# The first half of the output projection's weights gets room of its own and is split amid the merge gates

## The diff under test

The first half of `w_out` is loaded into room outside the ring (over `y` and part of the room behind it) once the last group of `ornn` is done, ahead of the load of `w_o_mla`; its high parts lie in three quarters at `high_at` and one at `at_qln`. Its split stands beside `gate` 10, 11, 12 and 15 instead of `omla` 3 and 4. The second half goes to slots 1 and 2 instead of 2 and 3, and is split beside the first `mix` group instead of the second. The parts of `merged` and the scratch of the second norm (`xs2`) move to other room. The first expert's w1 and w3 go to slots 0 and 3, w2 to the room outside the ring; w1 is issued right behind the second half of `w_out`, w3 after `omla`, and the rest, as before, after the last `mix` group.

```diff
--- before.py
+++ after.py
@@ -57,8 +57,7 @@
     plan += [("xrnn", 0), ("xrnn", 1), ("qlat", 0), ("kvlat", 0)]
     plan += [("gate", 0)] + [("mod", c) for c in range(4, 9)] + [("gate", 1)] + [("mod", c) for c in range(9, 12)]
     plan += [("uq", 0), ("ukv", 0), ("grnn", 0), ("grnn", 1)]
-    plan += [("ornn", 0), ("ornn", 1), ("gate", 2), ("gate", 3), ("omla", 0)]
-    plan += [("wout", 0), ("wout", 1)]
+    plan += [("ornn", 0), ("ornn", 1), ("gate", 2), ("gate", 3), ("wout", 0), ("omla", 0), ("wout", 1)]
     return plan
 
 
@@ -120,16 +119,17 @@
     plan += spread(("gate", 2), [("ornn", b) for b in (4, 4, 5, 5)])
     plan += spread("hT", [("ornn", b) for b in (6, 6, 7, 7)]) + spread("yatt", [("gate", 8), ("gate", 8), ("gate", 9), ("gate", 9)])
     plan += spread(("gate", 3), [("gate", b) for b in range(8, 12)]) + spread(("omla", 0), [("gate", b) for b in range(12, 16)])
-    plan += spread(("wout", 0), [("omla", b) for b in (3, 3, 4, 4)]) + spread(("wout", 1), [("mix", (1, 0))] * 4)
+    plan += spread(("wout", 0), [("gate", b) for b in (10, 11, 12, 15)]) + spread(("wout", 1), [("mix", (0, 0))] * 4)
     return plan
 
 
 CHUNK_SLOTS = {("gate", 0): 0, ("mod", 4): 1, ("mod", 5): 2, ("mod", 6): 3, ("mod", 7): 1, ("mod", 8): 2, ("gate", 1): 3,
                ("mod", 9): 1, ("mod", 10): 2, ("mod", 11): 0, ("uq", 0): 1, ("ukv", 0): 2, ("grnn", 0): 0, ("grnn", 1): 3}
+OWN = 4
 MIX = [(0, 0), (1, 0), (0, 1), (1, 1), (2, 0), (2, 1)]
 
 SPLIT_SLOTS = {("ornn", 0): (2, 3), ("ornn", 1): (0, 1), ("gate", 2): (2, 3), ("gate", 3): (0, 1),
-               ("omla", 0): (2, 3), ("wout", 0): (0, 1), ("wout", 1): (2, 3)}
+               ("omla", 0): (2, 3), ("wout", 0): (OWN, OWN), ("wout", 1): (1, 2)}
 
 
 def hybrid_step(nc, io, y_prompt, y_sample, new_ckv, new_krope, new_state):
@@ -197,6 +197,7 @@
         gbuf = view(at_xc, KT, NTOK)
         at_y = take(KT * NTOK)
         xs = view(at_y, NT, D)
+        xs2 = view(at_xc, NT, D)
         y = view(at_y, KT, NTOK)
         at_kl = take(SLOT)
         kT = view(at_kl, H, 512)
@@ -305,7 +306,10 @@
         y_hi, y_lo = blocks_r("y_hi", high_at, KT), blocks_r("y_lo", at_y, KT)
         hT_hi, hT_lo = blocks_r("hT_hi", at_q, KT), blocks_r("hT_lo", at_hT, KT)
         yatt_hi, yatt_lo = blocks_r("yatt_hi", at_q + H * NTOK, 4), blocks_r("yatt_lo", at_work, 4)
-        merged_hi, merged_lo = blocks_r("merged_hi", high_at, KT), blocks_r("merged_lo", at_kl, KT)
+        own_at = [at_y + SLOT // 4 * q for q in range(4)]
+        own_hi_at = [high_at + SLOT // 4 * q for q in range(3)] + [at_qln]
+        own_lo, own_hi = ([rounded(f"{name}{q}", at[q], SLOT // 4) for q in range(4)] for name, at in (("wout_lo", own_at), ("wout_hi", own_hi_at)))
+        merged_hi, merged_lo = blocks_r("merged_hi", at_q, KT), blocks_r("merged_lo", at_y + SLOT, KT)
         splits = split_plan()
         beside = {}
         for kind, which, _ in plan:
@@ -329,6 +333,8 @@
 
             if name in SPLIT_SLOTS:
                 lo_slot, hi_slot = SPLIT_SLOTS[name]
+                if lo_slot == OWN:
+                    return view(own_at[q], SLOT // 4), own_hi[q], own_lo[q]
                 return view(ring_at[lo_slot] + SLOT // 4 * q, SLOT // 4), ring_r[hi_slot][q], ring_r[lo_slot][q]
             whole, hi, lo = {"y": (y, y_hi, y_lo), "hT": (hT, hT_hi, hT_lo), "yatt": (yatt, yatt_hi, yatt_lo)}[name]
             if name == "yatt":
@@ -338,7 +344,7 @@
 
         ones_r, upper_r, sel = (rounded(n, a, *d) for n, a, d in zip(("ones_r", "upper_r", "sel"), exact_at, ((P,), (P,), (NT, NE))))
 
-        w_at = ((extra_at, extra_at + SLOT, ring_at[0]), ring_at[1:])
+        w_at = ((ring_at[0], ring_at[3], extra_at), (ring_at[1], ring_at[2], extra_at + SLOT))
 
         def map_of(k):
 
@@ -391,7 +397,7 @@
 
         def chunk_ap(key):
             kind, _ = key
-            at0 = ring_at[slot_of(key)]
+            at0 = at_y if slot_of(key) == OWN else ring_at[slot_of(key)]
             if kind in ("mod", "xrnn", "grnn", "gate", "ornn", "wout"):
                 return view(at0, KT, 512)
             if kind == "qlat":
@@ -443,7 +449,7 @@
         hi_made = {by: sem(f"high_parts_by_{by}") for by in ("act", "pool")}
         lo_made = {by: sem(f"low_parts_by_{by}") for by in ("dve", "pool")}
         merged_raw, merged_hi_ready = sem("merged_raw"), sem("merged_hi_ready")
-        loaded = [sem(f"ring{s}_loaded") for s in range(RING)]
+        loaded = [sem(f"ring{s}_loaded") for s in range(RING)] + [sem("wout_loaded")]
         const_in, x_in, vec_in, row_in, cache_in, lruw_in = (sem(n) for n in (
             "const_in", "x_in", "vec_in", "row_in", "cache_in", "lruw_in"))
         zeroed, dve_chain, act_chain = sem("zeroed"), sem("dve_chain"), sem("act_chain")
@@ -489,7 +495,8 @@
                     sp.dma_start(x[:, 0, :], io["x_prompt"][0]).then_inc(x_in, 16)
                     sp.dma_start(x[:, 1:3, :], io["x_sample"][0].rearrange("(t p) n -> p t n", p=P)).then_inc(x_in, 16)
                 if (kind, c) == ("wout", 0):
-                    sp.wait_ge(filled, done("gate", 15))
+                    sp.wait_ge(filled, done("ornn", 7))
+                if (kind, c) == ("wout", 1):
                     sp.dma_start(x2[:, 0, :], io["x_prompt"][0]).then_inc(x_in, 16)
                     sp.dma_start(x2[:, 1:3, :], io["x_sample"][0].rearrange("(t p) n -> p t n", p=P)).then_inc(x_in, 16)
                 dst = chunk_ap((kind, c))
@@ -527,14 +534,14 @@
                     sp.wait_ge(w_used[b], 4 * (n - 1) + g + 1)
                     unit_load(b, n, e, g)
 
-            sp.wait_ge(filled, chunk_end[chunk_no[("omla", 0)]])
             src = io["exp_w1"][0, 0].rearrange("(f p) n -> p f n", p=P)
             for g in range(2):
                 sp.dma_start(w1[0][:, 4 * g:4 * g + 4, :], src[:, 4 * g:4 * g + 4, :]).then_inc(w_loaded[0][g], 16)
-            sp.wait_ge(filled, chunk_end[nf - 1])
+            sp.wait_ge(filled, chunk_end[chunk_no[("omla", 0)]])
             src = io["exp_w3"][0, 0].rearrange("(f p) n -> p f n", p=P)
             for g in range(2):
                 sp.dma_start(w3[0][:, 4 * g:4 * g + 4, :], src[:, 4 * g:4 * g + 4, :]).then_inc(w_loaded[0][g], 16)
+            sp.wait_ge(filled, chunk_end[nf - 1])
             for g in range(2, 4):
                 unit_load(0, 0, 0, g)
             for g in range(4):
@@ -661,7 +668,8 @@
                     whole, hi, _ = split_parts(name, q)
                     if name in SPLIT_SLOTS:
                         act.wait_ge(loaded[slot_of(name)], 16 * loads(chunk_no[name]))
-                        act.wait_ge(filled, slot_free(SPLIT_SLOTS[name][1], chunk_no[name]))
+                        free = slot_free(SPLIT_SLOTS[name][1], chunk_no[name])
+                        act.wait_ge(filled, done("ornn", 7) if free is None else free)
                     elif name == "hT":
                         act.wait_ge(filled, done("score", len(UNITS) - 1))
                     else:
@@ -799,7 +807,7 @@
                     act.wait_ge(x_ready, MIX.index(which) + 1)
                     act.wait_ge(filled, done("ornn", 7))
 
-                    act.activation(xs[:, t, :], x2[:, t, :], ACT.Square, accum_out=ss[:, 9 + t:10 + t]).then_inc(sumsq, 1)
+                    act.activation(xs2[:, t, :], x2[:, t, :], ACT.Square, accum_out=ss[:, 9 + t:10 + t]).then_inc(sumsq, 1)
                     act.wait_ge(sumsq, NT + t + 1)
                     act.activation(rs[:, 9 + t:10 + t], ss[:, 9 + t:10 + t], ACT.Sqrt, scale=1.0 / D, bias=eps).then_inc(root, 1)
                 if kind == "kvlat" and which == 0:
@@ -879,7 +887,7 @@
             def stt(out, a, s, b, op0, op1):
                 return dve.scalar_tensor_tensor(out=out, in0=a, scalar=s, in1=b, op0=op0, op1=op1)
 
-            def norm_x(col, n_root, tiles, x):
+            def norm_x(col, n_root, tiles, x, xs):
                 dve.wait_ge(root, n_root)
                 cols = slice(col + tiles[0], col + tiles[-1] + 1)
                 chain(dve.reciprocal(rs[:, cols], rs[:, cols]))
@@ -1019,7 +1027,7 @@
                         tt(lo, whole, hi.bitcast(F32), ALU.subtract).then_inc(lo_made["dve"], 1)
                 if kind == "mix" and which in ((1, 1), (2, 0)):
 
-                    norm_x(9, 8 + which[0] - 1, [which[0] - 1], x2)
+                    norm_x(9, 8 + which[0] - 1, [which[0] - 1], x2, xs2)
                 if who == "dve":
                     dve.wait_ge(filled, n + 1)
                 if kind == "vec":
@@ -1036,7 +1044,7 @@
                         chain(stt(tanh_c, tanh_c, 1.0, va[:, CVEC:CVEC + 2 * KT].rearrange("p (a b) -> p a b", a=2), ALU.add, ALU.mult))
                         ts(silu_c[:, :, 0:2].rearrange("p f c -> p c f"), tanh_c, 0.5, ALU.mult).then_inc(silu_ready, 1)
                         dve.wait_ge(x_in, 32)
-                        norm_x(0, 1, range(NT), x)
+                        norm_x(0, 1, range(NT), x, xs)
```

(6 more changed lines are left out.)

## What the kernel has to compute

```python
gates = jax.nn.sigmoid(gate_logits).reshape(bsz, t_len, N_BRANCHES, D_MODEL)
merged = gates[:, :, 0] * (y_rnn @ lw['w_o_rnn']) + gates[:, :, 1] * (y_att @ lw['w_o_mla'])
mix = merged @ lw['w_out']
...
x = x + g1 * mix
h = rms_norm(x, lw['norm2_g']) * (1.0 + sc2) + sh2
x = x + g2 * hier_moe(h, lw)     # top-1 of 4 groups, top-2 of its 4 experts; each silu(h w1) * (h w3) @ w2
```

## The kernel as it stood

| | before |
|---|---|
| time, median of 3 runs | 762.5 us (761.73 to 763.05) |
| profiled execution: time, span | 766.99 us, 764.4 us |
| TensorE busy | 689.8 us (90% of the span) |
| VectorE busy | 453.9 us (59%) |
| ScalarE busy | 261.0 us (34%) |
| GpSimd busy | 109.0 us (14%) |
| GpSimd making low parts and copies (28 instructions of L605) | 68.7 us, 2477 ns each |
| one load of half of w_out, issue to landing | 9.3 us, 2048 KB |

### One profiled run, no edit

One profiled execution on the slowest core, in us unless ns is written; L12 is line 12 of the kernel. 1 busy time (PEld: TensorE's weight loads), 2 busy tenths in 40 slices (PEclk: granted clock), 3 DMA queues, 4 the chain that ended last, 5 costly groups with the idle time before them and its releaser, 6 DMA issues.

```text
span 764.4 us, 9243 instructions
## 1 busy us (share of the span) xinstructions
PE 689.8 (90%) x3308; PEld 410.0 (54%) x3308; DVE 453.9 (59%) x907; ACT 261.0 (34%) x487; POOL 109.0 (14%) x82
## 2 busy tenths in 40 slices
PE   3699999998999869989998995899999999998993
PEld 0355654444555436778997784644454445433531
DVE  0464227888557466645217646259877757766477
ACT  1510148886455433434333324122122222212111
POOL 2330001000000193313545500000000000000000
PEclk9999999999999967999999998799999999999797
DMA  9993377566000600030446209599999999999942
GB/s 343 362 286 112 132 271 256 207 250 220 1 0 1 220 1 1 1 111 1 143 164 237 91 1 376 216 394 393 394 397 394 393 392 393 395 395 393 393 180 82
DMA packets 77163, 171.84 MB, mean 225 GB/s; under 512 B 3032, under 2 KB 5696, under 8 KB 77120
## 3 DMA queue, kind: packets, MB, share of 16 engines
q1 hardware_dynamic: 74496, 167.52, 59.2%
q0 software_dynamic: 688, 1.57, 0.9%
q10 hardware_dynamic: 1936, 2.18, 0.8%
HBM read 169.53 MB, written 1.73 MB: 224 GB/s over the span
## 4 chain that ended last, share of the span: by engine, by line
PE 40%; DVE 6%; DMA 4%; issue 2%; ACT 2%; SPq 0%; DVEq 0%; ACTq 0%
PE bank L1566 13%; PE bank L1605 7%; DVE mem L872 4%; PE bank L1345 3%; PE bank L1347 3%; PE bank L1346 3%; PE bank L1517 3%; DMA mem<-in_exp_w 2%; PE bank L1539 2%; DMA mem<-in_w_out 1%; PE bank L1527 1%; PE bank L1486 1%; PE bank L1595 1%; PE bank L1580 1%; ACT mem L821 1%
## 5 line engine op out<-in xcount | busy, mean ns | idle before, releaser
L872 DVE TENSOR_TENSOR mem<-mem 128x512 f32<-128x512 f32 (+12 forms) x281 | 160.0, 583 | 44.1 <-ACT mem L709 15.5
L1399 PE MATMUL bank<-mem 128*128 128x384 f32 x384 | 129.3, 493 | 2.9 <-DVE mem L872 2.9
L1566 PE MATMUL bank<-mem 128*64 128x512 f32 x272 | 123.0, 604 | 2.0 <-DMA mem<-in_exp_w 1.2
L1567 PE MATMUL bank<-mem 128*64 128x512 f32 x272 | 123.0, 604 | 0.0
L1399 PEld LDWEIGHTS bank<-mem 128*128 128x128 f32 x384 | 72.3, 192 | 57.5 <-issue 8.5
L872 DVE TENSOR_TENSOR mem<-bank,mem 128x512 f32<-128x512 f32 (+1 forms) x110 | 71.9, 679 | 30.1 <-PE bank L1347 12.3
L1566 PEld LDWEIGHTS bank<-mem 128*64 128x64 f32 x272 | 37.5, 140 | 80.6 <-issue 76.8
L605 POOL TENSOR_TENSOR ring_r<-mem,ring_r 128x1024 fp32r<-128x1024 f32 x28 | 68.7, 2477 | 83.7 <-ACT ring_r L669 83.4
L1605 PE MATMUL bank<-mem 128*64 128x512 f32 x272 | 63.6, 610 | 1.5 <-ACT mem L831 1.5
L841 ACT ACTIVATE ye<-bank,mem 64x512 fp32r<-64x512 f32 x34 | 23.2, 682 | 67.8 <-PE bank L1605 67.4
L872 DVE TENSOR_TENSOR mem<-mem,bank 64x512 f32<-64x512 f32 x17 | 11.8, 692 | 57.2 <-ACT mem L821 57.2
(11 more groups left out here) (224 smaller groups left out, 1121.6 us busy)
## 6 DMA issues: line engine op xcount, KB each, us to landing
mem<-in_exp_w SPq DMA_DIRECT2D x102, 1024.0 KB, 14.2
mem<-in_w_mod SPq DMA_DIRECT2D x12, 2048.0 KB, 8.6
mem<-in_w_in SPq DMA_DIRECT2D x8, 2048.0 KB, 7.6
mem<-in_w_o_rnn SPq DMA_DIRECT2D x2, 2048.0 KB, 10.3
mem<-in_w_out SPq DMA_DIRECT2D x2, 2048.0 KB, 9.3
mem<-in_x_sample SPq DMA_DIRECT2D x2, 1024.0 KB, 9.4
mem<-in_w_o_mla SPq DMA_DIRECT2D x1, 2048.0 KB, 7.5
mem<-in_w_in SPq DMA_DIRECT2D x1, 1536.0 KB, 27.0
```

Of the source, the lines that this page charges most:

```text
L872: return dve.tensor_tensor(out, a, b, op, **kw)
L1399: mm = pe.matmul(b[:, 0:NTOK], w[:, f, P * (which % 4):P * (which % 4) + P], hT[:, f, :], start=(f == 0), stop=(f == KT - 1))
L1566: pe.matmul(banks[0][0:T, :], xk[:, f, :], w1[b][:, f, :], start=(f == 0), stop=(f == KT - 1))
L1567: mm = pe.matmul(banks[0][T:2 * T, :], xk[:, f, :], w3[b][:, f, :], start=(f == 0), stop=(f == KT - 1))
```

## Measured

New time over old: 0.9965, so close to no change.

| | before | changed |
|---|---|---|
| median, 22 runs of each | 763.1 us (761.12 to 769.18) | 762.0 us (755.4 to 763.95) |
| changed / before | | 0.9965, 95% interval 0.9948 to 0.9982 |
| profiled execution: time, span | 766.99 us, 764.4 us | 763.95 us, 761.8 us |
| TensorE busy | 689.8 us | 690.4 us |
| VectorE busy | 453.9 us | 446.6 us |

The changed kernel is faster by 0.35%: of 762.5 us that is 2.7 us, with the interval 1.4 to 4.0 us. The ratio comes from all runs and not from the two medians, whose quotient is 0.9986: the changed kernel's times fall in two groups, eight of them from 755.4 to 758.41 us thirteen from 761.09 to 763.95 us and one between, at 759.5 us, and the median lies in the second. All ratios are of fast runs; among the runs of the experiments, three of 825.53, 908.47 and 3862.63 us are slow and left out.

What follows compares the result with a forecast made beforehand. Between merge gates and first expert, the critical path was held to run through the first output weights' load. Gain 6.5 less 2.4, about 4 us, from 762.5 us: 758.4 us expected, 8 in 10 between 754.8 and 761.6.

Steps and rivals of the forecast that it cites:

- the chain of waits: Between merge gates and first expert: critical path leaves TensorE through the first output weights' load, 10.95 us, then ScalarE and VectorE.
- the late low parts: Before the output projection: ScalarE waits for the load, VectorE's low parts follow late, TensorE waits 5.4 us for them.
- 5.5 us of waiting: Before the output projection: TensorE's wait, about 5.5 us, is all the path gives back when the 10.95 us load leaves it.
- 1 us of slow products: Start of the output projection: products after a stall run slowly, 0.80 us for the first; about 1 us more gained.
- the early load: First output weights' load starts some 30 us earlier, taking its 10.95 us off the path.
- the moved split: Amid the gates: GpSimd gets its four pieces of 2.4 to 2.5 us earlier; counted against the gain, about 2.4 us.
- one piece of 2.4 us: GpSimd's queue: one new split piece falls between the attention projection's four weight pieces, needed at about 397 us; about 2.4 us later.
- move as a block: After the output projection: mixing and routing move up together, and the later expert loads shift with them.
- The first expert's earlier w3: Start of the first expert: it starts after a VectorE copy, not a load (488.64 us), so this buys nothing more.

## Review

### Why the forecast came out, though one of its reasons did not hold

**The main cause.** The change made the kernel faster because it moved GpSimd's four subtractions for the first output weights away from VectorE's merge of the two branches. Beside them, VectorE's operations with both inputs in SBUF took 1.5 to 2.7 us instead of 0.55 us, the merged activations' low parts came late, and TensorE stood at the start of the output projection. The stretch from the end of the attention projection to the end of the output projection fell from 44.7 to 38.8 us. With the weights loaded early but split at the old place it was 43.1 us, and with the four subtractions then cut to 8 of 1024 columns (which leaves the low part of these weights out of the result) 38.8 us: the collision alone cost 4.3 us there. With load and split both at their old times, cutting the subtractions brought it from 44.8 to 39.0 us. In the changed kernel TensorE is busy through all 38.81 us of this stretch, at the full granted clock.

**What the load was held to do.** The forecast had the chain of waits run through the load of the first output weights (issued at 396.54 us, 10.95 us long), with ScalarE standing behind it in its order, and took that for the reason of the late low parts. This step failed. The chain names what came last at each step; it does not say what the time would be without it. The late load alone, without the subtractions, cost 0.2 us (39.0 against 38.8 us). Loading early with the split left where it was gave 1.7 us (44.7 to 43.1 us), and the collision of GpSimd and VectorE was still there, 3.5 us earlier counted from the end of gate 11. The late load also made GpSimd's subtractions late, which may have cost TensorE up to about 2.5 us by itself (an estimate from the ends of the subtractions); that is a way through GpSimd, not through ScalarE, and no run shows it alone. The early load is needed so that the split can stand amid the gates.

**The size of the gain in that stretch.** About 6.5 us was forecast: 5.5 us of waiting and 1 us of slow products after it. 5.9 us was measured. TensorE's waiting was read rightly, whatever had caused it, and that is why the sum held. In part this was luck: the early load, which the forecast held to bring the gain, brought 1.7 us of it, and the moved split, which the forecast counted as a cost only, brought the rest because it took GpSimd's work away from the merge. The slow products belong to the wait: the granted clock between 420 and 440 us was 0.91 before and 1.00 in the changed kernel.

**The price in GpSimd's queue.** GpSimd takes its work in order, and one piece of 2.4 us, put in front of the attention projection's weights, was forecast to delay that projection. The price was 1.9 us (the stretch from gate 11 to the end of the attention projection went from 34.0 to 35.9 us), but in another place: TensorE waited 1.70 us in gate 12 (one of the sixteen groups of the merge gates), because the first piece of the new split stands ahead of the last piece of the weights that gate 12 needs, and only 0.34 us at the attention projection. With the third piece moved behind those of the attention projection's weights, that stretch was 35.2 us and gate 12's wait still 1.60 us. So the term was near in size and wrong in place.

**What moves up behind it.** The mixing, routing and experts were held to move as a block, and they do: from the end of the output projection to the first release of an expert buffer it is 493.08 - 457.74 = 35.34 us before and 490.39 - 455.06 = 35.33 us after, and from there to the end of the span 271.3 and 271.4 us. The first expert's earlier w3 was held to buy nothing; with it left in, and load and split put back, the kernel took 0.9995 (0.9965 to 1.0024) of the time before.

**The sum.** Forecast was 6.5 - 2.4, about 4 us. In the traces it is 5.9 - 1.9 = 4.0 us. The runs give 0.9965 of the time before, 2.7 us (1.4 to 4.0): of the 762.5 us that the forecast started from, 759.8 us, where 758.4 us was forecast. The changed kernel run again gave 3.5 us (0.9954, 0.9923 to 0.9984). The trace's 4.0 us lies at the rim of the first interval and within the second.

**The rule behind the main cause.** VectorE's two-input operations took 1.5 to 2.8 us instead of 0.55 us while GpSimd ran pieces of 2.6 to 2.7 us each, and 0.55 us again when these were cut away. The Trainium skill, page "SBUF — State Buffer", section "SBUF: two separate sides", says that a pair of ports is shared by VectorE and GpSimd and is "an exclusive lock, not a bandwidth split", taken by whichever starts first for its whole instruction, and that among VectorE's operations those with two SBUF inputs contend for it with a GpSimd operation that reads SBUF. The trace agrees: the longest of the slow operations, 2.73 us before, last about as long as one GpSimd piece (10.40 us for four), and the one with an input in PSUM keeps its 0.54 us. The same collision is still there in the changed kernel, beside the split of the second half of these weights: from 422.53 us on, three two-input operations of 128 x 512 took 7.39 us together, and 0.69 us each without GpSimd. It costs nothing there, since TensorE does not wait in that stretch.

### What to carry to other kernels

Work on GpSimd that nobody waits for can still set the pace, if it runs while VectorE does two-input SBUF work that somebody does wait for: look for one VectorE operation with two durations in the trace, and move the GpSimd work to where VectorE is idle, reads PSUM, or does work that nobody waits for. An engine that works through a list in order makes everything behind an inserted piece later, so check each consumer of what stands behind it, not only the next one. And a wait on the chain of waits is a candidate; taking the suspected cost away tells whether it was the cause.

### What was not expected of the hardware

From the first release of an expert buffer to the end, the same code took 271.3 us in the kernel before and 271.4 us in the changed one, but 758.0 - 489.73 = 268.3 us in the kernel that loaded early but split at the old place, and 270.0 us in the one with the third piece of the split moved back in GpSimd's queue. The granted clock of TensorE in the last experts goes with it. The windows from 700 to 730 us (PEclk is the column after POOL), changed kernel and then the one that loaded early but split at the old place:

```profile
700.00:710.00 10.00, 8.78 (x36) 3.60 (x34) 7.91 (x17) 1.46 (x3) 0.00 (x0) 0.83 1.05 388
710.00:720.00 10.00, 10.00 (x60) 7.08 (x58) 2.83 (x5) 2.13 (x4) 0.00 (x0) 0.76 1.04 398
720.00:730.00 10.00, 9.39 (x42) 3.83 (x38) 5.15 (x11) 1.37 (x3) 0.00 (x0) 0.90 1.05 395
```

```profile
700.00:710.00 10.00, 8.78 (x51) 4.70 (x47) 8.51 (x18) 2.83 (x5) 0.00 (x0) 1.00 1.05 387
710.00:720.00 10.00, 10.00 (x55) 5.89 (x54) 2.48 (x5) 0.77 (x2) 0.00 (x0) 0.83 1.04 397
720.00:730.00 10.00, 9.16 (x48) 3.85 (x48) 8.62 (x19) 1.47 (x3) 0.00 (x0) 1.00 1.05 396
```

At the two levels, 1.0 (2.4 GHz) and 0.5 (1.2 GHz), a mean of 0.83 in 10 us is 3.4 us at the lower one; over the 30 us it is (0.17 + 0.24 + 0.10) x 10 / 0.5 = 10.2 us in the changed kernel and 3.4 us in the other. The same three readings as in the other, 1.00, 0.83 and 1.00, go with about 268.3 us in both kernels whose subtractions were cut. So far down the program, and with the same work, the clock was worth about 3 us, as much as the whole change. A single pair of spans therefore says little about a change of this size; the stretches around the change say more. Whether the clock's fall there follows from the kernel or from chance is open: each kernel was profiled once or twice only. One and the same program can go either way over its whole length: of the changed kernel's 22 executions, the eight of 755.4 to 758.41 us had a mean granted clock of 0.959 to 0.964, and twelve of the thirteen of 761.09 to 763.95 us one of 0.954 to 0.958. Both its profiles are of long executions, so in which stretches the short ones kept the clock is not known.
